# Triangle inverse in 32 moving columns: levels 1 to 4 on stacked 32x32 diagonal blocks, with new orders of steps

## The diff under test

Levels 1 to 4 of the inverse stay within the two 32x32 diagonal blocks of a 64x64 matrix. The change keeps these blocks one above the other in a compact form `xc` of 32 columns. W multiplies the block-diagonal triangle `aab32` by `xc`; R multiplies by a stack of two 32x32 identities and so also has 32 moving columns; Y multiplies the transposed full form by `w` in 32 columns. ScalarE copies `w` in half the columns and `xt` in two halves, each scaled by a mask. VectorE writes the compact form (`d0`, `c0` to `c4`) and spreads it to the full form by a mask (`x0` to `x4`). Level 5 is as before. The gate weights `gup` share their place with `aab32` and come in after the last inverse. All four orders of steps are new, and in `LATE` the two `gates` items stand behind the second `var`.

```diff
-LATE = [("osb", 0), ("lb", 0), ("gates", 0), ("gates", 1), ("square", 0), ("unit", 0), ("var", 0), ("square", 1),
-        ("recip0", 0), ("recip1", 0), ("unit", 1), ("var", 1), ("recip0", 1), ("recip1", 1), ("unit", 2), ("norm", 0),
+LATE = [("osb", 0), ("lb", 0), ("square", 0), ("unit", 0), ("var", 0), ("square", 1),
+        ("recip0", 0), ("recip1", 0), ("unit", 1), ("var", 1), ("gates", 0), ("gates", 1), ("recip0", 1), ("recip1", 1), ("unit", 2), ("norm", 0),
...
 ORDER_PE = order("""
...
-s8.F s8.RB h7.C4 i4.W5 i4.R4 s8.T2 a2.O s8.Z1 s8.Z i4.Y5 a3.O s8.SA g9.G1 s8.OUT1 s8.OUT u0.U
+i4.R3 a3.O i4.Y4 s8.F s8.RB i4.W5 i4.R4 s8.T2 i4.Y5 s8.Z1 s8.Z u0.U s8.SA s8.OUT1 s8.OUT
 """)
...
                     sp.wait_ge(mix_dve, upto(MIX_DVE, "inv", len(BATCHES) - 1, f"x{LEVELS - 1}"))
+                    sp.dma_start(gup[:], gate_up).then_inc(gup_in, 16)
...
-                        s_.activation(ww[:, :, 0:m, :], sides(IB, 0, m), ACT.Copy).then_inc(mix_act, 1)
+                        w = C if j == LEVELS - 1 else CB
+                        s_.activation(ww[:, :, 0:m, 0:w], sides(IB, 0, m, w, 0, w), ACT.Copy).then_inc(mix_act, 1)
                     else:
                         act.wait_ge(mix_pe, last_of(MIX_PE, "inv", n, (f"W{j + 1}", f"R{j}")))
-                        s_.activation(xt[n % 2][:, :, 0:m, :], sides(IB, 256, m), ACT.Copy).then_inc(mix_act, 1)
+                        for hb in range(2):
+                            op = s_.activation(xt[n % 2][:, :, 0:m, CB * hb:CB * hb + CB], sides(IB, 256, m, CB, 0, CB), ACT.Copy,
+                                               scale=consts[:, K_HB + CB * hb:K_HB + CB * hb + 1])
+                        op.then_inc(mix_act, 1)
...
+                    elif s[0] == "c":
+                        j = int(s[1])
+                        dve.wait_ge(mix_pe, upto(MIX_PE, "inv", n, f"Y{j}"))
+                        b0 = NBIG + (j - 1) * CB
+                        mask = bytes_[:, b0:b0 + CB]
+                        v_.copy_predicated(xc[:, :, 0:m, :], sides_of(mask, m), sides(IB, 0, m, CB, 0, CB)).then_inc(mix_dve, 1)
+                    if s[0] == "x" and s != f"x{LEVELS - 1}":
+                        dve.wait_ge(mix_dve, upto(MIX_DVE, "inv", n, f"c{s[1]}"))
+                        v_.tensor_tensor(xx[:].rearrange("p b m (h n) -> p (b m) h n", h=2),
+                                         xc[:].rearrange("p b m n -> p (b m) n").unsqueeze(2).to_broadcast([P, 8, 2, CB]),
+                                         same_block.unsqueeze(1).to_broadcast([P, 8, 2, CB]),
+                                         ALU.mult).then_inc(mix_dve, 1)
...
                         for e in range(len(chunks)):
-                            if s[0] == "W":
+                            if s[0] == "R":
+                                mm = heads(IB, 256 + 2 * CB * e, CB, 0, [(1, of_batch(xx, e), stacked)])
+                            elif j == LAST:
                                 mm = heads(IB, 2 * C * e, C, 0, [(1, of_batch(aab, e), of_batch(xx, e))])
                             else:
-                                mm = heads(IB, 256 + 2 * C * e, C, 0, [(1, of_batch(xx, e), identity)])
+                                mm = heads(IB, 2 * CB * e, CB, 0, [(1, of_batch(aab32, e), of_batch(xc, e))])
...
-                                mm = heads(IB, 2 * C * e, C, 1, [(0, of_batch(x_t, e), of_batch(ww, e))])
+                                mm = heads(IB, 2 * CB * e, CB, 1, [(0, of_batch(x_t, e), of_batch(ww[:, :, :, 0:CB], e))])
...
                 if kind == "gates":
+                    if i == 0:
+                        pe.wait_ge(gup_in, 16)
                     for q in range(2):
```

More of the change, by code:

```diff
@@ L64 @@
 NVEC = 42
-K_ID, K_TRI, K_CTRI, K_TM, K_BLK, K_LT, K_LE, K_IST, K_CEN, K_RST = 0, 128, 256, 384, 512, 640, 704, 768, 832, 896
+K_ID, K_TRI, K_CTRI, K_TM, K_BLK, K_LT, K_LE, K_IST, K_CEN, K_LTB, K_SID, K_HB, K_RST = (
+    0, 128, 256, 384, 512, 640, 704, 768, 832, 896, 960, 992, 1056)
+CB = C // 2
 NK = K_RST + T
-NB = LEVELS * C
+NBIG = LEVELS * C
+NB = NBIG + 4 * CB
 RAW = 4
@@ L179 @@
 ORDER_PE = order("""
[L180 to L189, removed]
@@ L190 @@
-s5.S i3.Y4 g7.G0 s6.F s6.RB i3.W5 i3.R4 h6.C3 g7.G1 s6.T1 s6.T0 s6.T2 i3.Y5 h6.C2 g8.G0 s6.Z1 s6.Z i4.A i4.L
-s6.SA h6.C1 s6.OUT1 s6.OUT s6.S i4.W1 i4.R0 h6.C0 s7.F i4.Y1 s7.RB h6.C4 i4.W2 i4.R1 g8.G1 s7.T1 s7.T0 s7.T2
-i4.Y2 h7.C3 g9.G0 h7.C2 s7.Z1 s7.Z i4.W3 i4.R2 s7.SA h7.C1 s7.OUT1 i4.Y3 s7.OUT s7.S i4.W4 i4.R3 h7.C0 i4.Y4
-s8.F s8.RB h7.C4 i4.W5 i4.R4 s8.T2 a2.O s8.Z1 s8.Z i4.Y5 a3.O s8.SA g9.G1 s8.OUT1 s8.OUT u0.U
+m0.Q s0.F i0.A i0.L s0.RB a0.Q2 g0.G0 a0.Q1 i0.W1 i0.R0 g0.G1 i0.Y1 a0.Q0 i0.W2 s0.T0 i0.R1 s0.T1 s0.T2 m1.Q
@@ new lines @@
+i0.Y2 h0.C3 g1.G0 i0.W3 i0.R2 h0.C2 g1.G1 i0.Y3 s0.Z h0.C1 i0.W4 i0.R3 a1.Q2 h0.C0 i0.Y4 g2.G0 h0.C4 i0.W5 i0.R4
+a1.Q1 h1.C3 g2.G1 i0.Y5 h1.C2 a1.Q0 i1.A i1.L s0.SA g3.G0 i1.W1 i1.R0 s0.OUT s0.S h1.C1 i1.Y1 g3.G1 i1.W2 i1.R1
+h1.C0 s1.F s1.RB h1.C4 i1.Y2 s1.T0 s1.T1 s1.T2 g4.G0 i1.W3 i1.R2 s1.Z1 s1.Z h2.C3 g4.G1 i1.Y3 s1.SA h2.C2 i1.W4
+s1.OUT1 i1.R3 s1.OUT h2.C1 i1.Y4 s1.S h2.C0 i1.W5 i1.R4 s2.F s2.RB h2.C4 i1.Y5 a0.O s2.T0 s2.T1 i2.A i2.L s2.T2
+a2.Q2 h3.C3 g5.G0 h3.C2 i2.W1 i2.R0 s2.Z1 s2.Z a2.Q1 i2.Y1 s2.SA h3.C1 i2.W2 s2.OUT1 s2.OUT s2.S i2.R1 a2.Q0
@@ new lines @@
+s3.F i2.Y2 s3.RB h3.C0 i2.W3 i2.R2 g5.G1 h3.C4 s3.T0 s3.T1 s3.T2 i2.Y3 g6.G0 i2.W4 s3.Z1 i2.R3 s3.Z h4.C3 a1.O
+s3.SA i2.Y4 h4.C2 s3.OUT1 s3.OUT s3.S i2.W5 i2.R4 h4.C1 a3.Q2 h4.C0 s4.F s4.RB i2.Y5 h4.C4 s4.T1 s4.T0 s4.T2
+i3.A i3.L a3.Q1 g6.G1 i3.W1 i3.R0 s4.Z1 s4.Z h5.C3 a3.Q0 s4.SA i3.Y1 h5.C2 g7.G0 s4.OUT1 s4.OUT s4.S i3.W2 i3.R1
+h5.C1 g7.G1 s5.F s5.RB i3.Y2 h5.C0 g8.G0 s5.T0 s5.T1 s5.T2 i3.W3 i3.R2 h5.C4 s5.Z1 s5.Z i3.Y3 g8.G1 s5.SA i3.W4
+i3.R3 s5.OUT1 s5.OUT s5.S h6.C3 g9.G0 h6.C2 i3.Y4 s6.F h6.C1 s6.RB i3.W5 i3.R4 h6.C0 s6.T0 s6.T1 s6.T2 i3.Y5
@@ L194 @@
+h6.C4 i4.A i4.L s6.Z1 s6.Z a2.O i4.W1 i4.R0 s6.SA h7.C3 g9.G1 s6.OUT1 s6.OUT s6.S i4.Y1 h7.C2 i4.W2 s7.F s7.RB
+h7.C1 i4.R1 s7.T0 s7.T1 s7.T2 h7.C0 i4.Y2 s7.Z1 s7.Z i4.W3 i4.R2 s7.SA h7.C4 s7.OUT1 i4.Y3 s7.OUT s7.S i4.W4
+i4.R3 a3.O i4.Y4 s8.F s8.RB i4.W5 i4.R4 s8.T2 i4.Y5 s8.Z1 s8.Z u0.U s8.SA s8.OUT1 s8.OUT
 """)
 ORDER_ACT = order("""
-m0.z a0.z2 m0.exp i0.w1 i0.xt0 h0.exp1 a0.z1 h0.ln1 a0.z0 i0.xt1 i0.w2 m0.ln h0.exp0 h0.ln0 i0.xt2 i0.w3 s0.kh
-s0.bh m1.z g0.hi h0.w1 a1.z2 i0.xt3 i0.w4 h1.exp1 a1.z1 h1.ln1 i0.xt4 i0.w5 a1.z0 h1.exp0 s0.z h1.ln0 h0.w0
@@ L199 @@
[L199 to L207, removed]
+m0.z m0.exp a0.z2 m0.ln h0.exp1 a0.z1 i0.xt0 i0.w1 h0.ln1 a0.z0 i0.w2 i0.xt1 g0.hi h0.exp0 h0.ln0 i0.xt2 i0.w3
+s0.bh s0.kh m1.z h0.w1 s0.z g1.hi i0.xt3 i0.w4 h1.exp1 a1.z2 h1.ln1 h0.w0 h1.exp0 i0.xt4 i0.w5 a1.z1 h1.ln0
@@ new lines @@
+g2.hi a1.z0 h1.w1 s0.sa i1.xt0 i1.w1 s0.out h2.exp1 h2.ln1 i1.xt1 i1.w2 g3.hi h2.exp0 s1.bh s1.kh h2.ln0 s1.z
+i1.w3 i1.xt2 a0.wm s1.sa h1.w0 i1.w4 i1.xt3 h2.w1 g4.hi s1.out i1.xt4 i1.w5 h3.exp1 h3.ln1 h3.exp0 a0.o h3.ln0
+s2.bh s2.kh a2.z2 h2.w0 i2.w1 i2.xt0 s2.z a2.z1 s2.sa h3.w1 s2.out i2.xt1 i2.w2 h4.exp1 a2.z0 h4.ln1 i2.xt2
+i2.w3 h3.w0 g5.hi s3.bh s3.kh h4.exp0 m1.exp a1.wm h4.ln0 i2.w4 i2.xt3 s3.z m1.ln a1.o s3.sa h4.w1 s3.out i2.xt4
+i2.w5 a3.z2 h5.exp1 h5.ln1 s4.kh s4.bh h5.exp0 h5.ln0 a3.z1 i3.w1 s4.z i3.xt0 a3.z0 s4.sa h4.w0 h5.w1 g6.hi
@@ L208 @@
+s4.out i3.w2 i3.xt1 h6.exp1 h6.ln1 g7.hi h5.w0 s5.bh s5.kh i3.w3 i3.xt2 s5.z h6.exp0 h6.ln0 s5.sa g8.hi i3.xt3
+s5.out i3.w4 a2.wm h6.w1 i3.xt4 i3.w5 h7.exp1 s6.kh s6.bh h7.ln1 h7.exp0 s6.z h7.ln0 i4.xt0 s6.sa i4.w1 a2.o
+h6.w0 s6.out g9.hi h7.w1 i4.xt1 i4.w2 s7.bh s7.kh s7.z i4.xt2 s7.sa i4.w3 h7.w0 a3.wm s7.out i4.xt3 i4.w4 a3.o
+i4.w5 i4.xt4 s8.z s8.sa s8.out
 """)
 ORDER_DVE = order("""
-i0.x0 i0.aab m0.min s0.aak s0.arb s0.ark h0.min1 i0.x1 h0.max1 h0.hi1 h0.lo1 h0.min0 m0.max h0.s3 m0.hi i0.x2
@@ L212 @@
[L212 to L221, removed]
@@ L222 @@
-i4.aab s6.decay h6.s1 h7.min1 s6.s h6.s0 i4.x1 s7.arb s7.aak h7.min0 s7.ark h6.s4 h7.max1 h7.hi1 h7.lo1 g8.raw
-i4.x2 h7.s3 h7.max0 s7.v h7.hi0 h7.lo0 h7.s2 g8.lo s7.decay h7.s1 i4.x3 s7.s h7.s0 i4.x4 s8.arb s8.ark s8.aak
-h7.s4 s8.v i4.x5 g9.raw g9.lo
+m0.min i0.aab i0.d0 i0.c0 i0.aab32 i0.x0 s0.ark s0.arb h0.min1 m0.max m0.hi m0.lo s0.aak g0.raw i0.c1 i0.x1 h0.max1
+h0.hi1 h0.lo1 h0.min0 g0.lo i0.c2 i0.x2 h0.s3 h0.max0 h0.s2 h0.hi0 s0.v h0.lo0 i0.c3 i0.x3 h1.min1 h0.s1 g1.raw
+g1.lo h0.s0 i0.c4 i0.x4 h1.max1 h1.hi1 h1.lo1 h1.min0 h0.s4 h1.s3 g2.raw i0.x5 h1.max0 h1.s2 h1.hi0 i1.aab32
@@ new lines @@
+i1.d0 i1.c0 i1.aab i1.x0 h1.lo0 s0.decay g2.lo i1.c1 i1.x1 h1.s1 s0.s h2.min1 g3.raw h1.s0 s1.aak s1.ark s1.arb
+h2.min0 i1.c2 i1.x2 h1.s4 h2.max1 h2.hi1 h2.lo1 s1.v g3.lo h2.s3 h2.max0 h2.hi0 h2.lo0 i1.c3 i1.x3 s1.decay
+h2.s2 g4.raw h2.s1 i1.c4 i1.x4 s1.s h2.s0 h3.min1 g4.lo s2.aak h3.min0 i1.x5 s2.arb s2.ark h3.max1 h3.hi1 h3.lo1
+h2.s4 i2.aab i2.aab32 h3.s3 i2.d0 i2.c0 i2.x0 s2.v h3.max0 h3.s2 h3.hi0 h3.lo0 i2.c1 s2.decay h3.s1 i2.x1 h4.min1 s2.s
```

(78 more changed lines are left out.)

## The program it belongs to

```python
def step(S, inp):
    r_t, w_t, k_t, v_t, kk_t, a_t = inp
    sa = jnp.einsum('bhvk,bhk->bhv', S, -kk_t)
    S = (S * w_t[:, :, None, :] + sa[..., None] * (kk_t * a_t)[:, :, None, :]
         + v_t[..., None] * k_t[:, :, None, :])
    y = jnp.einsum('bhvk,bhk->bhv', S, r_t)
    return S, y
...
merged = (jax.nn.sigmoid(gate_sb) * (o_sb @ w_branch_sb[l])
          + jax.nn.sigmoid(gate_rw) * (o_rw @ w_branch_rw[l]))
```

## Baseline

| | |
|---|---|
| median of 3 runs | 900.76 us (900.19 to 901.32) |
| the profiled execution's own time | 899.89 us |
| its span in the profile | 898.1 us |
| TensorE (PE) busy | 872.8 us, 97% |
| TensorE weight loads (PEld) busy | 725.0 us, 81% |
| VectorE (DVE) busy | 486.9 us, 54% |
| ScalarE (ACT) busy | 410.8 us, 46% |
| granted TensorE clock, mean | 0.993 |

### One profiled run, no edit

The page is one execution under the profiler, slowest core; times in us unless marked ns, Lnnn a source line. Parts: engine busy times, 40 slices in busy tenths (PEclk is TensorE's granted clock), DMA queues, the critical chain, the costliest instruction groups (busy, mean ns, idle before and its releaser), DMA issues.

```text
span 898.1 us, 19063 instructions
## 1 busy us (share of the span) xinstructions
PE 872.8 (97%) x8257; PEld 725.0 (81%) x8257; DVE 486.9 (54%) x643; ACT 410.8 (46%) x572; POOL 93.1 (10%) x92
## 2 busy tenths in 40 slices
PE   4899999999999999999999999999999999999997
PEld 3899999877777788767888898888888888888886
DVE  5349998537667745719676664444444444422243
ACT  5246555449878765755344443223333222211331
POOL 2014444311010101032200000000000000000000
PEclk9899999999999999999999999999999999999999
DMA  9322323321111112141277413333333332232321
GB/s 287 86 78 65 95 75 90 119 72 38 37 39 38 38 47 65 38 127 51 73 214 249 143 47 114 96 94 94 93 93 93 93 93 93 87 101 94 99 89 70
DMA packets 109150, 83.34 MB, mean 93 GB/s; under 512 B 2910, under 2 KB 99464, under 8 KB 108824
## 3 DMA queue, kind: packets, MB, share of 16 engines
q1 hardware_dynamic: 109080, 82.29, 30.2%
HBM read 76.51 MB, written 5.77 MB: 92 GB/s over the span
## 4 chain that ended last, share of the span: by engine, by line
PE 92%; DVE 4%; DMA 1%; issue 1%; ACT 1%; SPq 0%; DVEq 0%; ACTq 0%
PE psum L571 47%; PE psum L1796 18%; PE psum L1547 9%; PE psum L1584 6%; PE psum L1721 2%; PE psum L1839 2%; PE psum L1448 1%; DVE w_lo L561 1%; PE psum L1731 1%; PE psum L1702 1%; PE psum L1750 1%; DMA w_raw<-in_w_in 1%; DVE shift_diff L1123 1%; PE psum L1439 1%; DVE k_mod L1163 1%
## 5 line engine op out<-in xcount | busy, mean ns | idle before, releaser
L571 PE MATMUL psum<-h_hi,w_hi 128*128 128x512 f32 (+1 forms) x736 | 231.8, 350 | 4.3 <-DVE w_lo L561 4.3
L571 PE MATMUL psum<-h_lo,w_hi 128*128 128x512 f32 (+1 forms) x736 | 230.7, 349 | 0.0
L571 PE MATMUL psum<-h_hi,w_lo 128*128 128x512 f32 (+1 forms) x736 | 229.5, 347 | 0.0
L571 PEld LDWEIGHTS psum<-h_hi,w_hi 128*128 128x128 f32 x736 | 128.7, 190 | 25.9 <-DVE w_lo L561 5.0
L561 DVE TENSOR_TENSOR w_lo<-w_raw,w_hi 128x1024 fp32r<-128x1024 f32 x69 | 88.2, 1280 | 109.9 <-ACT w_hi L556 105.5
L571 PEld LDWEIGHTS psum<-h_lo,w_hi 128*128 128x128 f32 x736 | 128.6, 189 | 18.6 <-issue 0.5
L571 PEld LDWEIGHTS psum<-h_hi,w_lo 128*128 128x128 f32 x736 | 128.8, 190 | 17.6
L1054 ACT ACTIVATE w_hi<-w_raw 128x1024 fp32r<-128x1024 f32 x44 | 46.7, 1061 | 171.7 <-PE psum L571 164.4
L1394 DVE TENSOR_TENSOR w_lo<-w_raw,w_hi 128x1024 fp32r<-128x1024 f32 x44 | 53.9, 1225 | 130.6 <-ACT w_hi L1054 126.5
L556 ACT ACTIVATE w_hi<-w_raw 128x1024 fp32r<-128x1024 f32 x70 | 73.8, 1056 | 76.3 <-PE psum L1796 55.9
L1796 PE MATMUL psum<-w_hi,act_hi 128*128 128x512 f32 x144 | 45.7, 390 | 0.0
(11 more groups left out here) (300 smaller groups left out, 1529.6 us busy)
## 6 DMA issues: line engine op xcount, KB each, us to landing
w_raw<-in_w_in SPq DMA_DIRECT2D x42, 512.0 KB, 3.9
w_raw<-in_w_g SPq DMA_DIRECT2D x22, 512.0 KB, 3.7
w_raw<-in_w_u SPq DMA_DIRECT2D x22, 512.0 KB, 3.7
w_raw<-in_w_d SPq DMA_DIRECT2D x22, 512.0 KB, 3.5
w_raw<-in_w_out SPq DMA_DIRECT2D x8, 512.0 KB, 5.8
kept_gates<-gate_raw SPq DMA_DIRECT2D x10, 256.0 KB, 3.0
sig_t<-kept_gates SPq DMA_DIRECT2D x10, 256.0 KB, 2.9
x_in<-in_x SPq DMA_DIRECT2D x4, 512.0 KB, 6.3
```

Source lines behind the costliest of these rows:

```text
L571: mm = nc.tensor.matmul(o, w[:, (w0 + i) * P:(w0 + i + 1) * P], xs[:, k, c0:c1], start=(n == 0), stop=(n == total - 1))
```

## A guess before measuring

The prediction took TensorE to bound the mixed stage. From 900.8 us it took off 2 us for narrower matmuls and added 4.5 us for the stage's end, about 903 us, range 891 to 908 us.

## Timing with the edit

Slower: a run takes 0.66% more time than it did.

The changed kernel takes 906.54 us (median of four runs, 903.35 to 908.25), against 900.48 us (899.38 to 901.32) for the kernel before: a ratio of 1.0066, 95% interval 1.0043 to 1.0090. It is slower by 6.1 us.

What follows compares the result with a forecast made beforehand.

Steps and rivals of the forecast that it cites:

- TensorE bounds the stage: Mixed stage: TensorE busy 194.6 of 197 us, so extra VectorE writes and split ScalarE copies can be hidden.
- Narrower moving columns are worth 2 us and not 15: W, R, Y of levels 1 to 4: 2 us gained; 15 us if space followed moving columns, for 890 us.
- The floor is on the stationary side: Small TensorE matmuls: weight load, about 55 ns for half, seems to set the spacing; the stationary side is not halved.
- The end of the stage costs 4.5 us: After the last output: some 3.5 us of TensorE idle no longer covered, plus 1 us for fewer long products.
- 1 us for fewer long products: Last two chunks of the mixed stage: fewer long products are left among them, 1 us added to the cost.

## Afterwards

### Why the prediction was right, and which term was too small

The main cause is the new end of the mixed stage. Put into the kernel before by itself (the first unit ahead of the last output, the gate products behind the second var), it costs 7.0 us (906.67 against 899.64 us); the whole change, on the same occasion, costs 7.9 us. The narrow inverse, which the change is about, brings nothing to set against it. The forecast was 903 us, slower by about 2 us, within 891 to 908 us; 906.54 us was measured, slower by 6.1 us. The direction and the mechanism were right, but the size was less than half of what came. In the forecast's terms, a gain of 2 us and a cost of 4.5 us became no gain that was measured, 7.0 us for the end and some 0.9 us for the rest; all three were off the same way, and the wide range took it in.

**TensorE bounds the stage: right.** It is busy 194.5 of 197 us after as before, although VectorE has 140.7 us of work there and had 124.0. That more VectorE work can be hidden depends on the orders: the new inverse in the old orders and with the old end took 904.97 us, 4.7 us over before. TensorE's waits there came to 4.4 us against 1.3, of which 1.8 us were for the masked triangle, which VectorE wrote fourth in that run and second before. The forecast had put no price on this. The new orders of the mixed stage seem to pay most of it back, for the change as a whole lies only 0.9 us over the new end alone; that the parts simply add up is assumed here, as no run has the old orders with the new end.

**Narrower moving columns are worth 2 us and not 15: right, and even the 2 us are not there.** With the moving columns of the same products halved and all orders kept, the kernel before took 899.88 us against 900.23 us, ratio 1.0000 (0.9991 to 1.0010). The 32 records of a W take 0.49 us and took 0.52 us; for each of the four 64x64 tiles that is 61 ns a record and was 65 ns.

**The floor is on the stationary side: shown for the space, not for the sum.** The forecast took the weight load for the floor, with a stationary side that is not halved. With the stationary side halved too, the same W takes 0.28 us, 35 ns a record and tile, and the median load of R falls from 135 to 106 ns. The Trainium skill, page "TensorE: Matmul & The Clock Gate", section "LDWEIGHTS (loading the stationary operand)", has the load time go with the stationary columns alone, at columns/1.2 ns; an estimate from it is 53 ns for 64 columns and 27 ns for 32. The spaces measured with 32 moving columns, 61 and 35 ns, lie 8 ns above these, and between 64 and 32 columns the load got 29 ns shorter, so the trace agrees. That it is the load, and not another step that goes with the stationary columns, no run here isolates. The whole kernel gained only 3.3 us from it. A good part of the rest went where 64x64 and 64x32 blocks meet, 0.10 to 0.2 us at most of these places; not all of it is accounted for.

**The end of the stage costs 4.5 us: the term that was mis-sized; the new end alone measured 7.0 us.** The mechanism was right. The forecast had TensorE idle some 3.5 us behind the last output, for the copy, the rounding of the attention output and the squares; the trace shows a wait of 3.04 us for exactly that. What the sum left out is what the gap does to the clock. Up to the gap the granted clock was 1.00; in the 10 us that hold the return it was 0.83 in one profile and 0.66 in another, so part of that stretch ran at 1.2 and not 2.4 GHz. With the same work between, the two var pairs stood 7.30 us apart before, and stand 8.84, 9.06 and 9.73 us apart in the three profiles that have the gap: 1.5 to 2.4 us more. The same page's section "HAM oscillation — how this bites in real kernels" tells of a kernel that starts slow again after each wait for a DMA; the trace agrees in that the clock fell behind a wait, here one for ScalarE. Where the gate products were put back into the gap, the wait fell to 0.48 us, the pairs stood 7.29 us apart, and the kernel took 903.22 us (1.0035 of before, 1.0021 to 1.0050).

**The first unit ahead of the last output also opens small waits**, which the forecast had within its 1 us for fewer long products: 0.5 us for the copy of `sa` between the last products of the recurrence, and 0.5 us for the last output's copy once the gates stand behind it. With the gates put back, 3.0 us over before remain. By the trace, with the first unit's 5.76 us taken out on both sides, they are 0.9 us between the first block of the stage and the last output (198.82 against 197.91 us) and 0.8 us from there to the first var pair (5.46 against 4.70 us). The rest of the 3.0 us is not placed: the profiled execution, at 900.93 us, was the fastest of its five, 2.3 us below their median.

### What to carry to other kernels

Before halving the moving side of small matmuls, look at the space between their starts and ask which side sets it: here 32 records took 0.49 us with 32 moving columns and 0.52 us with 64, and only halving the stationary side as well brought it down, to 0.28 us. When an order of steps is redone, look at the last step of a stage as well: a long product that is run early is then missing as a cover for the chain of copies behind the last output. Price a gap on TensorE at its length and at what the clock loses behind it; here 3.0 us of waiting came with 1.5 to 2.4 us lost to slow matmuls.

### What the runs showed of the hardware that was not expected

- A wait of 3.04 us, in a kernel whose TensorE was busy 97% of its span, was enough to bring the granted clock below 1.00 behind it, in all three profiles that have it; how much it took differed from execution to execution (1.5, 1.8 and 2.4 us).
- The same holds at the start: behind the same 3.5 us wait the granted clock of the stretch from 30 to 40 us was 0.75 in the profile of before and 1.00 in that of after, and the mixed stage began at 193.47 and 191.22 us. Two executions of the changed kernel itself differ too, 1.00 and 0.90, with the stage beginning at 191.22 and 192.71 us. Single profiles of one program can differ by 1.5 us in this way.
- Records of 64x32 tiles follow each other at 8.8 ns (0.28 us for 32), against 15 to 16 ns for 64x64 tiles; but where 64x64 and 64x32 blocks met, the blocks beside the change took 0.10 to 0.2 us longer at most places (0.51 against 0.37 us, 0.40 against 0.28 us).
